# The last late tile ahead of the last low half of h, and the mean ahead of the next product

## The edit

In the three transitions the step "take(7)", which evicts the last late tile, moves ahead of the low half of the last tile of h (a new step "low"). The mean of part 1 follows on it, and the head of part 0 comes after the mean; before, TensorE had the head ahead of the mean. In the first two transitions the weight conversion "ahead(7)" moves behind the head in the order (it acts in the first alone). VectorE's code for a low half becomes a function, `low_of`; the transitions are `(0, 1, 0)`, `(1, 0, 0)` and `(1, 1, 0)` by layer, part and token part of the new norm.

```diff
             take(6)
             piece(5)
             steps("nrm", 0, range(3, KT))
+            take(7)
+            order.append(("low",) + nxt + (0, KT - 1))
+            order.extend((("mean", L, w, 1), ("head", L, w, 0, 0)))
             ahead(7)
-            take(7)
-            order.append(("head", L, w, 0, 0))
-            order.append(("mean", L, w, 1))
             piece(6)
             steps("res", 1, range(KT))
             order.append(("head", L, w, 1, 0))
...
                 take(6)
                 steps("nrm", 0, range(3, KT))
                 take(7)
-                order.extend((("head", L, w, 0, 0), ("mean", L, w, 1), ("head", L, w, 1, 0)))
+                order.append(("low",) + nxt + (0, KT - 1))
+                order.extend((("mean", L, w, 1), ("head", L, w, 0, 0)))
+                order.append(("head", L, w, 1, 0))
                 steps("res", 1, range(KT))
                 order.append(("head", L, w, 2, 0))
                 steps("sq", 1, range(KT))
...
+def LAST_LOW_APART(e):
+
+    return e[1:4] in ((0, 1, 0), (1, 0, 0), (1, 1, 0))
...
+            def low_of(e, j):
+
+                if j not in LOW_V:
+                    return
+                _, L, w, s = e[:4]
+                t0, t1, v = span(e)
+                dve.wait_ge(hhi_ready, NRM[("nrm", L, w, s, j)])
+                if e[1:4] == (0, 1, 0):
+                    dve.wait_ge(h_whole, LOW_V.index(j) + 1)
+                dve.scalar_tensor_tensor(h_lo[:, j, t0:t1], affine_at(e[:4] + (j,)), coef[:, L, 3 * w, j, v:v + 1],
+                                         h_hi[:, j, t0:t1].bitcast(F32), ALU.add, ALU.subtract).then_inc(hlo_ready_v, 1)
...
+                elif kind == "low":
+                    low_of(("nrm",) + e[1:], e[4])
...
-                    for j in ((k - 1, k) if k == KT - 1 else (k - 1,)):
-                        if j in LOW_V:
-                            dve.wait_ge(hhi_ready, NRM[("nrm", L, w, s, j)])
-                            if e[1:4] == (0, 1, 0):
-                                dve.wait_ge(h_whole, LOW_V.index(j) + 1)
-                            dve.scalar_tensor_tensor(h_lo[:, j, t0:t1], affine_at(e[:4] + (j,)), coef[:, L, 3 * w, j, v:v + 1],
-                                                     h_hi[:, j, t0:t1].bitcast(F32), ALU.add,
-                                                     ALU.subtract).then_inc(hlo_ready_v, 1)
+                    low_of(e, k - 1)
+                    if k == KT - 1 and not LAST_LOW_APART(e):
+                        low_of(e, k)
```

## The computation

```python
def rmsnorm(x, g):
    y = xf * lax.rsqrt(jnp.mean(xf * xf, axis=-1, keepdims=True) + RMS_EPS)
    return (y * g.astype(jnp.float32)).astype(x.dtype)

def modulate(h, shift, scale):
    return h * (1 + scale) + shift

# in the layer, for x (and for the context stream xc in layer 0)
    x = x + mod_lat[2] * rmsnorm(y_lat, g_mix_post[i])       # end of a transition's old part
    h = modulate(rmsnorm(x, g_pre), shift, scale)            # start of the new part
    a, u = jnp.split(h @ w_ffn_in, 2, axis=-1)               # first product of the FFN
    ...
    p = h @ w_in                                             # first product of the next mixer
```

## Baseline

| | before |
|---|---|
| median of 3 runs | 1669.43 us |
| profiled execution, its own time | 1674.94 us |
| its span | 1673.1 us |
| mean granted TensorE clock | 0.983 |
| TensorE matmul (PE) busy | 1599.6 us, 96% |
| VectorE (DVE) busy | 731.0 us, 44% |
| ScalarE (ACT) busy | 568.6 us, 34% |
| GpSimd (POOL) busy | 587.2 us, 35% |
| share of PE in the chain that ended last | 85% |

### Profiler output for the unedited kernel

How to read it: one execution, slowest core, us unless ns; L and a number is a source line. 1 busy time by engine, 2 the same in 40 slices (tenths; PEclk the granted TensorE clock), 3 DMA queues, 4 the chain that set the end, 5 groups by cost and what they waited for, 6 DMA issues and landing times.

```text
span 1673.1 us, 23258 instructions
## 1 busy us (share of the span) xinstructions
PE 1599.6 (96%) x9320; PEld 1350.5 (81%) x9320; DVE 731.0 (44%) x1210; ACT 568.6 (34%) x918; POOL 587.2 (35%) x309
## 2 busy tenths in 40 slices
PE   5999999999899999999999989999989999999997
PEld 2778877877689989998999757787886888888887
DVE  2500325835656515662366573045754321221137
ACT  4533213523633313441144254432523422222221
POOL 1422211324424523563255223232132443444441
PEclk9999999989999999999999999999999999999999
DMA  9444331155312212212221342531071222222221
GB/s 372 162 165 150 127 119 65 39 192 189 141 51 76 89 38 76 76 64 70 69 76 64 138 151 96 174 114 58 27 277 51 82 94 100 88 100 97 92 89 63
DMA packets 49166, 182.37 MB, mean 109 GB/s; under 512 B 5106, under 2 KB 10098, under 8 KB 42164
## 3 DMA queue, kind: packets, MB, share of 16 engines
q1 hardware_dynamic: 42930, 167.28, 28.1%
q10 hardware_dynamic: 6146, 13.83, 2.4%
HBM read 169.55 MB, written 11.53 MB: 108 GB/s over the span
## 4 chain that ended last, share of the span: by engine, by line
PE 85%; DVE 5%; ACT 3%; DMA 3%; issue 1%; POOL 1%; SPq 1%; ACTq 0%; DVEq 0%; POOLq 0%
PE A L981 58%; PE A L1227 7%; PE N L1227 4%; PE G L1227 4%; DMA raw<-stream 2%; PE N L1001 1%; PE G L1278 1%; DMA raw<-modw 1%; PE G L1001 1%; PE A L1123 1%; PE G L1089 1%; PE A L1161 1%; PE A L1155 1%; PE N L1073 1%; PE G L1130 1%
## 5 line engine op out<-in xcount | busy, mean ns | idle before, releaser
L919 POOL TENSOR_TENSOR w_lo<-raw,w_hi 128x1024 fp32r<-128x1024 f32 (+2 forms) x163 | 379.9, 2333 | 718.7 <-ACT w_hi L1305 681.8
L981 PE MATMUL A<-h_hi,w_hi 128*128 128x512 f32 (+1 forms) x1264 | 416.9, 361 | 23.2 <-POOL h_lo L964 11.0
L981 PE MATMUL A<-h_hi,w_lo 128*128 128x512 f32 (+1 forms) x1264 | 407.5, 353 | 0.0
L981 PE MATMUL A<-h_lo,w_hi 128*128 128x512 f32 (+1 forms) x1264 | 406.9, 353 | 0.0
L1305 ACT ACTIVATE w_hi<-raw 128x1024 fp32r<-128x1024 f32 (+2 forms) x163 | 167.2, 1028 | 390.3 <-PE A L981 343.4
L981 PEld LDWEIGHTS A<-h_hi,w_hi 128*128 128x128 f32 x1264 | 224.0, 191 | 81.5 <-POOL h_lo L964 17.8
L981 PEld LDWEIGHTS A<-h_hi,w_lo 128*128 128x128 f32 x1264 | 224.7, 191 | 32.7
L981 PEld LDWEIGHTS A<-h_lo,w_hi 128*128 128x128 f32 x1264 | 224.2, 191 | 31.9 <-issue 0.5
L981 PE MATMUL A<-g_hi,w_hi 128*128 128x512 f32 (+1 forms) x480 | 147.7, 351 | 3.8 <-DVE g_lo L1786 2.0
L981 PE MATMUL A<-g_lo,w_hi 128*128 128x512 f32 (+1 forms) x480 | 146.8, 349 | 0.0
L981 PE MATMUL A<-g_hi,w_lo 128*128 128x512 f32 (+1 forms) x480 | 146.8, 349 | 0.0
(11 more groups left out here) (303 smaller groups left out, 2582.6 us busy)
## 6 DMA issues: line engine op xcount, KB each, us to landing
raw<-stream SPq DMA_DIRECT2D x150, 512.0 KB, 3.2
mraw<-modw SPq DMA_DIRECT2D x38, 1024.0 KB, 4.8
raw<-pairs SPq DMA_DIRECT2D x18, 512.0 KB, 4.6
raw<-modw SPq DMA_DIRECT2D x6, 1024.0 KB, 14.7
x<-x_keep ACTq DMA_DIRECT2D x4, 1536.0 KB, 14.7
raw<-stream SPq DMA_DIRECT2D x16, 384.0 KB, 2.9
mraw<-pairs SPq DMA_DIRECT2D x9, 512.0 KB, 3.3
x_keep<-x SPq DMA_DIRECT2D x4, 768.0 KB, 22.4
```

Source lines behind the costliest of these rows:

```text
L919: pool.tensor_tensor(lo, like_chunk(n, raw[:, n % RAW, 0:WIDTH[n]]), hi.bitcast(F32), ALU.subtract).then_inc(lo_done, 1)
L981: m = pe.matmul(dst[:, t0:t1], a, b[:, k, t0:t1], start=(first and p == 0), stop=(last and p == 2))
```

## On the chip

Slower: a run takes 1.3% more time than it did.

The changed kernel is slower: 1691.43 us, the median of 5 runs (1687.03 to 1694.54), against 1665.89 us for 5 runs of the kernel before (1664.78 to 1673.53). The ratio is 1.0128 with a 95% interval of 1.0101 to 1.0154; the two medians alone divide to 1.0153, at the upper end of it. In us the change so costs about 21 by the ratio and 25.5 by the medians.

A forecast was written before the change was run, and what follows sets the result against it. TensorE was taken to set the pace at the end of the three transitions. Heads of 5.4 + 5.4 + 2.7 less 4.7 us gave 8.8; 1669.4 + 8.8 + 7.5 for the clock gave 1685.7 us; predicted 1685, range 1676 to 1692.

The forecast's parts named there:

- The head behind the mean: In the three transitions TensorE runs the whole head after the mean, no longer in waits for h: 5.4 + 5.4 + 2.7 us lost.
- The lower clock: Behind each new idle stretch of TensorE, with the head in it, a lower clock costs 2.5 us, 7.5 us in all.
- The earlier take: The last take no longer waits for the last low half; the mean comes 2.15, 1.51 and 1.02 us earlier, 4.7 in all.
- VectorE has updated x by the time TensorE reaches the squares: At each changed transition's end TensorE sets the pace; an earlier mean helps only if TensorE gets through its queue earlier.
- The rival: VectorE's chain from mean over x to squares ends last: head costs nothing, 4.7 us won, 1664.7 us; no separate chance given.

## Afterwards

### Why the prediction was right, and where one step of it missed

The forecast was 1685 us, 15.6 us slower (its sum gave 16.3), with a range of 1676 to 1692; measured were 1691.4 us against 1665.9 us (ratio 1.0128, 1.0101 to 1.0154), and in a second measurement a ratio of 1.0107 (1.0077 to 1.0138). The first median is only 0.6 us inside the upper edge of the range, and that it stayed inside is partly luck: its last 5 us or so stand outside the three transitions, of which alone the forecast spoke. For the three transitions the sum was close, 16.3 against 16.65 us, with three small errors that cancel in part.

**Main cause: the next product stands behind the mean in TensorE's queue.** Before, TensorE worked off the first output tile of the next product (the head, 24 matmuls) in the gaps in which it waited for tiles of h. Now the mean stands in front and waits for VectorE's last take, so the gaps become one idle stretch of 7.48, 10.14 and 5.76 us, and the whole head is still to be done between the mean and the squares of the next norm, on which everything later waits. With the head alone put back in front of the mean, and VectorE's new order kept, the kernel took 0.9994 (0.9975 to 1.0013) of the time before. So the order on TensorE is the shown cause of the whole loss, within the 2.2 us that the interval leaves. The loss is the head's own 13.8 us and 6.8 us of the lower clock behind the idle stretches, less 4.0 us by which the mean comes earlier.

**Point by point, for the sum of the three transitions:**

- *The head behind the mean costs 5.4 + 5.4 + 2.7 = 13.5 us.* Right. With the clock held at full speed by repeated products in front of the mean, from mean to first square the transitions took 13.82 us more than before, 5.52 + 5.50 + 2.80.
- *The lower clock costs about 7.5 us, 2.5 in each transition.* Right in the sum. In the kernel before an idle wait of 2.60 us was followed by a stretch at a mean clock of 0.62; behind the new idle stretches the clock was 0.89, 0.80 and 0.75 between mean and squares. With TensorE kept busy on repeated products in front of the mean it was 1.00 in all three, and they took 33.23 instead of 40.07 us: 6.84 us. The flat 2.5 us a transition stood for 1.49, 2.58 and 2.77. The Trainium skill, "TensorE: Matmul & The Clock Gate", Part 1, "What's actually happening", says of the clock that "the default state is throttled, and activity releases the throttle"; the traces agree, as in the changed kernel the granted clock was 0.50 when TensorE took up work again at 426.93 us and 1.00 from 430.5 us on. Work whose result is thrown away counted as well: with it the clock stayed at 1.00. Both levels are plain in the rows of the changed kernel: a 512-column matmul starts 0.42 us after the one before at the lower one (granted clock 0.50) and 0.22 us at the full one (1.00):

```profile
428.35 0.63 PE L988 MATMUL A<-h_lo,w_hi 128*128 128x512 f32 x1
428.77 0.63 PE L988 MATMUL A<-h_hi,w_lo 128*128 128x512 f32 x1
...
440.67 0.39 PE L988 MATMUL A<-h_lo,w_hi 128*128 128x512 f32 x1
440.89 0.39 PE L988 MATMUL A<-h_hi,w_lo 128*128 128x512 f32 x1
```

- *The earlier take brings the mean forward by 2.15, 1.51 and 1.02 us.* This is the step that missed, in the second transition: measured from VectorE's last norm step to the mean were 2.16, 0.81 and 1.04 us, 4.01 us instead of 4.7. The sum took VectorE's wait and work for the low half away and left the take's own length unchanged. But in its new place the squaring in the second transition's take runs beside GpSimd's low half of k = 6 and takes 1.15 us instead of 0.43 us (rows in the last section); the 0.72 us more are the 0.70 us that are missing. With the take put back behind the low half, the mean still in front of the head, the squaring took 0.43 us again and the mean started 4.02 us later in all than in the change, which confirms the smaller gain.
- *VectorE has updated x by the time TensorE reaches the squares, so an earlier mean doesn't help unless TensorE gets through its queue earlier.* Right for the changed kernel: in its first transition VectorE was done with x at 436.11, and TensorE came to the squares at 441.12. In the kernel before it held by a small margin. In the first transition VectorE's last update of x ended at 443.64, after TensorE's arrival at 442.15, and about 1.3 us before the square that needs it started; in the other two transitions this margin was about 0.1 and 0.5 us.
- *The rival: if VectorE's chain from the mean over x to the squares ended last, the head behind the mean would cost nothing, and the kernel would take 1664.7 us.* It fell: in the changed kernel VectorE's last update of x ended 5.0, 4.9 and 2.7 us before TensorE reached the squares.

The parts measured add up: 13.8 + 6.8 less 4.0 = 16.6 us, against 16.65 us in the trace of the change. The first measurement's ratio stands for some 21 us, and the 5 us beyond the transitions were not located; the second stands for 17.9 us, with 16.4 us in the transitions. That the excess of the first is further time at the lower clock is likely by its runs' mean clocks (0.974 to 0.977 in four of the five runs, against 0.978 to 0.980 in the second measurement), but not shown.

### What to carry to other kernels

TensorE took the steps in the order given, so all that stood behind the waiting mean waited with it. Before a short step is moved ahead of a long one, ask whether the long one was filling the wait: here 4 us of earlier start were paid for with 13.8 us of work that had run in gaps. Where TensorE is made to stand still for several microseconds, add what the clock costs behind it (here about 7 us over three stops), which can be tested by filling the gap with throwaway matmuls. And a step that is moved lands beside other work: its length has to be read for its new neighbours too.

### What the runs showed of the hardware

Four traces show the same: a VectorE product of two operands in SBUF, started while a GpSimd instruction that reads SBUF was running, ended 0.28 or 0.29 us after GpSimd's instruction and took 1.15 to 1.18 us (the change, twice, the kernel with the head put back, and that with TensorE kept busy). In the changed kernel, GpSimd's low half and VectorE's squaring of the last take, from the timelines of POOL and DVE:

```profile
985.65 1.27 POOL L971 TENSOR_TENSOR h_lo<-y,h_hi 128x512 fp32r<-128x512 f32 x1 [0.90 <-ACT h_hi L1639]
...
986.06 1.15 DVE L2011 TENSOR_TENSOR N<-y 128x256 f32<-128x256 f32 x1
```

The DVE row ends 0.29 us after the POOL row, having taken 1.15 us. In the kernel with the take put back behind the low half it started after GpSimd's end:

```profile
984.36 1.27 POOL L971 TENSOR_TENSOR h_lo<-y,h_hi 128x512 fp32r<-128x512 f32 x1 [0.89 <-ACT h_hi L1639]
...
986.28 0.43 DVE L2011 TENSOR_TENSOR N<-y 128x256 f32<-128x256 f32 x1
```

The same form took 0.43 us. In the first and third transitions the take multiplies an operand in PSUM by one in SBUF and kept its 0.43 us, though GpSimd's low half ran beside it (425.34 to 426.60 us, with the product at 425.89). The Trainium skill, "SBUF — State Buffer", "Who interferes with whom", says that a VectorE instruction with two SBUF inputs contends with a GpSimd instruction that reads SBUF; the trace agrees.
